# Two rows ahead of the own tiles computed on the first own tile's weights; prefix order and chunkwise outputs rearranged

## What was changed

1. `narrow` and `last_rows` go. A copy of the last two rows of `hT` is kept (`last2`), and in the first own tile each ly, mg and mp weight group, while in its slot, is also used for the two columns (`before_cols`, `before_projections`); ScalarE and VectorE finish these columns there. The ten loads are given up: 150 are left.
2. The prefix program is split into `prefix_tile` and `last_tile`. The normalised rows of chunks 0 and 1 of the tile after next are made at the end of a tile, not inside the following one; `lru_exps` is split in two (`lru_exps`, `lru_roots`) with other work between; several evictions and convolutions are reordered; GpSimd's eight conversions come in four pairs.
3. Outputs by chunk: the last normalisation of the FFN is done for each chunk of 128 rows, not for all four at once.
4. In every own tile the last half projection is put behind the first full chunk of the output projection.

```diff
 # TensorE
-        def narrow(ti, kind, n_cols, per, *srcs):
...
+        def before_cols(ti, m, *parts):
+            b = ssd_bank(("e2", ti, m), ("e2_r", ti, m))
+            pe.wait_ge(*on("last2"))
+            for i, (w, co) in enumerate(parts):
+                for kc in range(8):
+                    mm = pe.do.matmul(bank[b][:, 2 * i:2 * i + 2], w[:, kc, co:co + 128], last2[:, kc, :], start=(kc == 0), stop=(kc == 7))
+            mm.then_inc(*up("p_mix", "e2", ti, m))
+
+        def before_projections(ti, q, w):
+            if q == 0:
+                take(1, ("mp2", ti), ("mp2_r", ti))
+                pe.wait_ge(*on("yT_c", ti - 1, 3))
+                pe.wait_ge(*on("y_b2", ti))
+            for m in (2 * q, 2 * q + 1):
+                for k, act2 in ((0, y_a2), (1, y_b2)):
+                    for kc in range(8):
+                        mm = pe.do.matmul(bank[1][:, (8 * k + m) * 2:(8 * k + m) * 2 + 2], ...)
...
-        def prefix_tile(ti, mode):
+        def prefix_tile(ti):
...
-            B_T(ti, 6)
+            B_T(ti, 7)
             lx_ahead(ti, 0)
+            norm_T(1, nx, 1, 6)
             ri(ti, 2)
-            norm_T(1, nx, 0, 6)
+            norm_T(1, nx, 2, 7)
             ri(ti, 3)
-            for j in range(1, NJ):
-                norm_T(1, nx, j, (6, 7, 4, 5)[j])
+            norm_T(1, nx, 3, 4)
...
+            ri(nx, 1)
+            norm_T(1, nx + 1, 0, 6)
...
 # TensorE, last_tile (was prefix_tile in mode "H")
-                narrow(ti, "ly", 8, 1, last)
...
-            narrow(ti, "mg", 16, 2, last, last)
 # TensorE, own_tile
                 if ti == F0 and h == 1:
-                    last_rows(ti - 1)
+                    y_T(ti - 1, 3)
...
             gates(ti, 0, gw, 0)
+            if ti == F0:
+                before_cols(ti, 0, (yw, 0), (yw, 128), (gw, 0), (gw, 256))
...
             projections(ti, 1, w0, 2)
+            if ti == F0:
+                before_projections(ti, 0, w0)
...
-            for a in range(2):
-                for m in (6, 7):
-                    half_projections(ti, m, a, pw, (3 if a == 0 else 1) - m % 2)
-            w_out(ti)
+            for a, m in ((0, 6), (0, 7), (1, 6)):
+                half_projections(ti, m, a, pw, (3 if a == 0 else 1) - m % 2)
...
+            for j in wo_chunks(ti):
+                w_out(ti, j, w0, w1)
+                if j == 0:
+                    half_projections(ti, 7, 1, pw, 0)
 # ScalarE, own_tile
             gates_out(ti, 0)
+            if i_f == 0:
+                before_out(ti, 0)
...
+                    if h == 1:
+                        act.wait_ge(*on("dn_s", ti, j))
+                        rstd(S_D + j, R_DN + j, 1, C_EPS, "a_ffn", "dn_r", ti, j)
...
-            act.wait_ge(*on("dn_s", ti))
-            rstd(S_D, R_DN, NJ, C_EPS, "a_ffn", "dn_r", ti)
 # VectorE, prefix_tile
             lru_scan(ti, 0)
-            for j in range(NJ):
-                norm_h(1, nx, j)
+            norm_h(1, nx, 2)
+            norm_h(1, nx, 3)
...
+            decays(nx)
+            norm_h(1, nx + 1, 0)
+            norm_h(1, nx + 1, 1)
 # VectorE, own_tile
-            for j in DOWN_J:
+            for i, j in enumerate(DOWN_J):
                 dve.wait_ge(*on("dn_q", ti, 1, j))
+                TT(stat[:, S_D + j:S_D + j + 1], stat[:, Q_D + j:Q_D + j + 1], stat[:, Q_D + NJ + j:Q_D + NJ + j + 1], ALU.add).then_inc(*up("v_ffn", "dn_s", ti, j))
                 TT(dw1(j), bank[4 + j], rowb[:, R_PN2 + 512:R_PN2 + 1024], ALU.mult).then_inc(*up("v_ffn", "dn_w", ti, 1, j))
...
+                if i > 0:
+                    down_out(ti, DOWN_J[i - 1])
+            down_out(ti, DOWN_J[-1])
 # GpSimd
                 if mode == "S":
                     before_s(ti + 1)
+                    lru_keep(ti, 0)
+                    convert(2)
+                    lru_keep(ti, 1)
+                    before_l(ti + 1)
+                    convert(2)
+                    lru_keep(ti, 2)
+                    convert(2)
+                    lru_keep(ti, 3)
+                    convert(2)
+                    continue
+                pool.wait_ge(*on("nm_c", 1, ti, NJ - 1))
+                pool.do.tensor_copy(out=last2[:, :, :], in_=hT_of(ti)[:, :, T - 2:T]).then_inc(*up("g_mix", "last2"))
```

More of the change, by code:

```diff
@@ L171, in build_program @@
     merged2 = sb("merged2", [128, 8, 2], BF16)
+    last2 = sb("last2", [128, 8, 2], BF16)
     ly2 = sb("ly2", [128, 8, 2], F32)
@@ L548, in half_projections, with w_out @@
             mm.then_inc(*up("p_mix", "mp", ti, m, a))
[L550 to L565, removed]
+        def w_out(ti, j, w0, w1):
+            pe.wait_ge(*on("mg_add", ti, 7, 1 if j in (2, 3) else 0))
+            if j in (2, 3):
+                pe.wait_ge(*on("mg_add", ti, 6, 1))
+            for h, w in ((0, w0), (1, w1)):
+                b = 2 * wo_pr(ti, j) + h
+                take(b, ("wo", ti, j, h), ("wo_y", ti, j))
+                for kc in range(8):
+                    if j == HALO:
+                        mm = pe.do.matmul(bank[b][0:2, :], merged2[:, kc, :], w[:, kc, :], start=(kc == 0), stop=(kc == 7))
+                    else:
+                        mm = pe.do.matmul(bank[b], mergedT[:, kc, j * 128:(j + 1) * 128], w[:, kc, :], start=(kc == 0), stop=(kc == 7))
+            mm.then_inc(*up("p_mix", "wo", ti, j))
         def xb_kept(ti, i):
@@ L573, in lx_kept @@
             lx_pair(ti, p, kept("lx", p // 2), 0)
-        def narrow(ti, kind, n_cols, per, *srcs):
[L577 to L586, removed]
+        def before_cols(ti, m, *parts):
[12 more added lines that the diff above has]
+                for k, act2 in ((0, y_a2), (1, y_b2)):
                     for kc in range(8):
-                        mm = pe.do.matmul(bank[b][:, col * 2:col * 2 + 2], w[:, kc, co:co + 128], act2[:, kc, :], start=(kc == 0), stop=(kc == 7))
-                mm.then_inc(*up("p_mix", kind + "2", ti, g))
-                tally.same(("w_free", k), (kind + "2", ti, g))
+                        mm = pe.do.matmul(bank[1][:, (8 * k + m) * 2:(8 * k + m) * 2 + 2], w[:, kc, 256 * k + (m % 2) * 128:256 * k + (m % 2) * 128 + 128],
+                                          act2[:, kc, :], start=(kc == 0), stop=(kc == 7))
+            mm.then_inc(*up("p_mix", "mp2", ti, q))
         def lx_ahead(ti, p):
@@ L632, in prefix_tile, with last_tile @@
             xs_T(ti, 3, 5)
[L633 to L639, removed]
+            dt_in(nx, 4)
             xb_kept(nx, 1)
             state_in(ti, 0)
+            ri(ti, 6)
             lx_ahead(ti, 2)
+            ri(ti, 7)
             xb_kept(nx, 2)
+            xb_kept(nx, 3)
+            decays(nx, 2)
+            xb_kept(nx, 4)
+            ri(nx, 0)
+            lx_ahead(ti, 3)
+            xb_kept(nx, 5)
+            ri(nx, 1)
+            norm_T(1, nx + 1, 0, 6)
+        def last_tile(ti):
+            nx = ti + 1
+            B_T(ti, 7)
+            lx_ahead(ti, 0)
+            norm_T(1, nx, 1, 6)
+            ri(ti, 2)
+            norm_T(1, nx, 2, 7)
+            ri(ti, 3)
+            norm_T(1, nx, 3, 4)
+            xs_T(ti, 0, 4)
+            xs_T(ti, 1, 5)
+            lx_ahead(ti, 1)
+            ri(ti, 4)
+            ri(ti, 5)
+            xs_T(ti, 2, 4)
+            xs_T(ti, 3, 5)
+            for h in range(2):
+                k, w = weights(ti, "z", h)
+                z_chunk(ti, 3, h, k, w, 6 + h)
+            sums(ti, 4)
+            state_in(ti, 0)
             ri(ti, 6)
             ri(ti, 7)
-            xb_kept(nx, 3)
-            if mode == "H":
-                last = hT_of(ti)[:, :, T - 2:T]
-                narrow(ti, "ly", 8, 1, last)
[L652 to L659, removed]
             front(ti, 3)
@@ L745, in own_tile @@
                 gates(ti, r + 1, gw, 0)
-                tally.same(("w_free", gk), ("mg", ti, r + 1))
+                if ti == F0:
+                    co = (r + 1) % 2 * 128
+                    before_cols(ti, r + 1, (yw, 2 * co), (yw, 2 * co + 128), (gw, co), (gw, 256 + co))
+                    tally.same(("w_free", yk), ("e2", ti, r + 1))
+                tally.same(("w_free", gk), ("e2", ti, r + 1) if ti == F0 else ("mg", ti, r + 1))
                 y_off(ti, r + 1)
@@ L755, in own_tile @@
             gates(ti, 5, w2, 1)
-            tally.same(("w_free", k2), ("mg", ti, 5))
+            if ti == F0:
+                before_cols(ti, 4, (w2, 0), (w2, 256), (w2, 128), (w2, 384))
+            tally.same(("w_free", k2), ("e2", ti, 4) if ti == F0 else ("mg", ti, 5))
             k3, w3 = weights(ti, "mg", 3)
             gates(ti, 6, w3, 2)
+            ssd_k[0] |= 3
             y_T(ti, 3)
             gates(ti, 7, w3, 0)
-            tally.same(("w_free", k3), ("mg", ti, 7))
+            if ti == F0:
+                before_cols(ti, 6, (w3, 0), (w3, 256), (w3, 128), (w3, 384))
+            tally.same(("w_free", k3), ("e2", ti, 6) if ti == F0 else ("mg", ti, 7))
             pe.wait_ge(*on("yT_c", ti, 3))
@@ L766, in own_tile @@
```

(244 more changed lines are left out.)

32 lines of the change are left out of this document (4 added, 28 removed).

## What the kernel has to compute

```python
h = rmsnorm(x, mix_pre_norm)
u_z, u_xbc, u_dt, u_ly, u_lx, u_g = split(h @ w_in)
y_a = ssd_mixer(u_z, u_xbc, u_dt, ...)    # causal conv, chunked scan, gated norm
y_b = rglru_mixer(u_ly, u_lx, ...)        # gelu(u_ly) * scan(gates(conv(u_lx)))
g = sigmoid(u_g + gate_b)                 # two gates per channel
merged = g[a] * (y_a @ w_proj_ssm) + g[b] * (y_b @ w_proj_lru)
x = x + rmsnorm(merged @ w_out)
up = causal_dwconv3(rmsnorm(x) @ w_ffn_up)   # looks two rows back
f = (gelu(up_gate) * up_value) @ w_ffn_down
x = x + rmsnorm(f)
```

## Baseline

| | |
|---|---|
| time, median of 3 | 1774.19 us |
| profiled execution, its own time | 1768.42 us |
| its span, slowest core | 1766.8 us |
| PE / PEld busy | 1461.3 us (83%) / 759.2 us (43%) |
| DVE / ACT busy | 1301.1 us (74%) / 1104.4 us (63%) |
| POOL busy | 140.5 us (8%) |
| chain that ended last | PE 52%, ACT 17%, issue 16%, DVE 12%, DMA 2%, POOL 1% |
| HBM read / written | 274.67 MB / 47.19 MB |
| weight-slot loads | 160 of 1 MB |

### One profiled run, no edit

One profiled execution on the slowest core, in us unless ns is written; L12 is line 12 of the kernel. 1 busy time (PEld: TensorE's weight loads), 2 busy tenths in 40 slices (PEclk: granted clock), 3 DMA queues, 4 the chain that ended last, 5 costly groups with the idle time before them and its releaser, 6 DMA issues.

```text
span 1766.8 us, 26932 instructions; the slowest of 8 cores (1759.8 to 1766.8 us)
## 1 busy us (share of the span) xinstructions
PE 1461.3 (83%) x8830; PEld 759.2 (43%) x8830; DVE 1301.1 (74%) x1987; ACT 1104.4 (63%) x2051; POOL 140.5 (8%) x229
## 2 busy tenths in 40 slices
PE   3665657654798989999889899998989998898997
PEld 2232323222354457744445544444554444445443
DVE  2776868777489658838995795789659758975982
ACT  2868778685379555525993654489466537963641
POOL 5021121201000100000001000000100000000000
PEclk9877777876799999999999999999999999999998
DMA  9999999999622423354225245522424551234332
GB/s 208 122 242 110 140 109 140 133 147 196 217 94 98 153 111 127 138 190 167 96 73 190 98 189 181 177 98 89 171 97 164 194 191 49 113 131 162 144 149 90
DMA packets 81966, 251.21 MB, mean 142 GB/s; under 512 B 5666, under 2 KB 52130, under 8 KB 60452
## 3 DMA queue, kind: packets, MB, share of 16 engines
q1 hardware_dynamic: 33988, 210.66, 33.8%
q0 software_dynamic: 47840, 38.83, 20.7%
HBM read 274.67 MB, written 47.19 MB: 182 GB/s over the span
## 4 chain that ended last, share of the span: by engine, by line
PE 52%; ACT 17%; issue 16%; DVE 12%; DMA 2%; POOL 1%; ACTq 0%; DVEq 0%; SPq 0%; POOLq 0%
PE ps_pair L361 16%; PE ps_pair L690 15%; PE ps_pair L811 8%; ACT s_gen L842 5%; DVE s_gen L1278 4%; PE ps_pair L445 3%; PE ps_pair L687 3%; ACT s_junk L842 2%; PE ps_pair L562 2%; ACT L842 2%; DVE s_gen L1275 2%; DVE s_ssm_state L1275 1%; ACT s_xcb L842 1%; DVE s_ybuf L1275 1%; DVE s_x_tok L1278 1%
## 5 line engine op out<-in xcount | busy, mean ns | idle before, releaser
L1278 DVE SCALAR_TENSOR_TENSOR s_gen<-ps_pair,s_cvec,s_gen 128x509 f32<-128x509 f32 (+2 forms) x720 | 486.3, 741 | 62.5 <-ACT s_edge L842 59.8
L361 PE MATMUL ps_pair<-s_hT,s_slot 128*128 128x512 bf16 (+1 forms) x1664 | 377.1, 384 | 21.9 <-ACT s_gen L842 8.8
L842 ACT ACTIVATE s_gen<-ps_pair,s_cvec 128x512 f32<-128x512 f32 x304 | 219.5, 773 | 171.4 <-PE ps_pair L690 67.8
L690 PE MATMUL ps_pair<-s_hT,s_slot 128*128 128x512 bf16 (+1 forms) x1296 | 258.4, 362 | 12.7 <-ACT s_hT L842 12.7
L361 PEld LDWEIGHTS ps_pair<-s_hT,s_slot 128*128 128x128 bf16 x1664 | 160.5, 99 | 225.2 <-issue 49.9
L690 PEld LDWEIGHTS ps_pair<-s_hT,s_slot 128*128 128x128 bf16 x1296 | 128.4, 99 | 140.3 <-issue 13.6
L811 PE MATMUL ps_pair<-s_slot,s_regA 128*128 128x512 bf16 x768 | 169.8, 379 | 5.8 <-DVE s_gen L1278 4.8
L842 ACT ACTIVATE s_junk<-ps_pair 128x512 bf16<-128x512 f32 (+2 forms) x49 | 36.4, 743 | 172.7 <-PE ps_pair L562 89.5
L842 ACT ACT_TABLE_LOAD x91 | 116.8, 1283 | 38.6 <-DVE s_gen L1278 13.4
L842 ACT ACTIVATE s_gen<-s_gen,s_cst 128x512 f32<-128x512 f32 x192 | 136.1, 774 | 0.4
L361 PE MATMUL ps_pair<-s_regB,s_slot 128*128 128x512 bf16 (+2 forms) x576 | 129.2, 377 | 8.2 <-DVE s_ssm_state L1275 3.0
(11 more groups left out here) (199 smaller groups left out, 2038.2 us busy)
## 6 DMA issues: line engine op xcount, KB each, us to landing
s_slot<-wscr SPq DMA_DIRECT2D x160, 1024.0 KB, 6.1
s_x_tok<-x SPq DMA_DIRECT2D x36, 512.0 KB, 9.0
wscr<-w_up POOLq DMA_DIRECT2D x12, 1024.0 KB, 89.4
out<-s_x_tok SPq DMA_DIRECT2D x16, 512.0 KB, 3.1
wscr<-w_down POOLq DMA_DIRECT2D x6, 1024.0 KB, 99.3
s_gen<-x SPq DMA_DIRECT2D x12, 512.0 KB, 5.9
s_slot<-w_in POOLq DMA_DIRECT2D x4, 1024.0 KB, 39.1
wscr<-w_in POOLq DMA_DIRECT2D x4, 1024.0 KB, 61.6
```

The source lines that it names most:

```text
L361: mm = pe.do.matmul(out, w[:, kc, co:co + 128], act_T[:, kc, cs], start=(kc == 0), stop=(kc == 7))
L690: mm = pe.do.matmul(pair[pr][:, k, ts], w[:, kc, co:co + 128], hT[:, kc, ts], start=(kc == 0), stop=(kc == 7))
L842: return act.do.activation(out=out, in_=in_, func=func, **kw)
L1278: return dve.do.scalar_tensor_tensor(out=out, in0=a, scalar=s, in1=b, op0=op0, op1=op1)
```

## Timing with the edit

The kernel now needs 1.3% less time.

The changed kernel took 1751.2 us; its ratio to the kernel before is 0.9871, 95% interval 0.9854 to 0.9888, which is 22.9 us of 1774.12. (In half of the executions of the changed kernel one die ran at a lower granted clock and the time was longer; such executions are left out of all comparisons.) The two profiled executions took 1768.42 and 1751.21 us with spans of 1766.8 and 1749.5 us, so they show 17.3 us of it; the execution profiled before was 5.7 us under the median of its fellows, 1774.12 us.

The account below looks back on a forecast made before the run. It took weight slots to bound the stretch before the first own tile, ScalarE and VectorE that tile, and latency between engines the prefix. Terms -15 + 8 - 8 - 5 - 4 = -24 us gave 1750 us, between 1733 and 1765.

Parts of the forecast that it names:

- The slot waits go: Between prefix and first own tile: without ten loads both TensorE waits for weight slots, 10.62 and 6.60 us, go; minus 15 us.
- The two rows return in the first own tile: First own tile: 320 narrow matmuls, 10 us of TensorE, and some twenty small ScalarE operations move there; plus 8 us.
- The prefix order: Prefix tiles, where no engine is full: less latency between engines, 2 to 3 us in each of three to four; minus 8 us.
- moving two normalisations to the tile's end shortens the chain from scan to transposed rows: Prefix tiles: the mechanism claimed for the prefix order's minus 8 us, 2 to 3 us per tile.
- The way to lose that the prediction named: Prefix order adds 6 us of waiting in each of four tiles, extra columns stall first own tile's banks: 1782 us; slower 0.07.
- The end: After the last chunk: only two of six output operations remain behind it, table load of 1.28 us in old chain; minus 5 us.
- The tile boundaries: Output by chunk saves some 1 to 2 us at each of three tile boundaries; minus 4 us.
- The sum: Whole kernel: -15 + 8 - 8 - 5 - 4 = -24 us, that is 1750 us.

## Review

### Why the prediction was right

Forecast was 1750 us between 1733 and 1765, faster with 0.88; 1751.2 us was measured. The main cause is the ten weight loads of 1 MB that are gone. TensorE waited twice for them at the start of the first own tile, 10.62 and 6.60 us. The stage from the H tile's last scan to the first z matmul fell from 64.4 to 48.4 us. With the two rows' new place alone in the kernel before it was 49.0 us, and with the ten loads put back into the changed kernel, without the matmuls that belong to them, 63.8 us. With these loads back and GpSimd's conversions of the weights kept in the changed kernel's order, the kernel took 1772.1 us: nearly the whole gain was gone. Point by point:

- **The slot waits go, minus 15 us.** Right: minus 16.0 us. As forecast, VectorE's convolutions then set the pace, one xb pair each 4.2 to 5.0 us. The two waits do not have the same reason: during the first, GpSimd's conversions held 55.1% of the DMA engines' time and the loads 47.6%; ahead of the second, from 464.0 to 468.7 us, the engines were idle (share 0.00), and the load started only when the narrow matmuls had freed its slot.
- **The two rows return in the first own tile, plus 8 us.** Right: from z to the FFN's first matmul the traces have 165.6 us before and 173.7 us after, and 173.5 us with that part alone.
- **The prefix order, minus 8 us.** The size was near (the H tile's last scan started 6.5 us earlier), but by luck: the mechanism was wrong. The step that failed is "moving two normalisations to the tile's end shortens the chain from scan to transposed rows". The step from a tile's first to its second scan pair, where they had stood, grew from 18.1 to 20.5 us in the second tile and from 18.3 to 20.0 us in the third, and the step from a tile's last pair to the next tile's first, where they went, grew too (26.3 to 28.0 and 26.3 to 26.7 us). The gain came between the third and the fourth pair (26.3 to 16.6 and 24.1 to 16.4 us), and with the last two gate matmuls behind the xb pairs again the kernel took 1759.1 us and the H tile began 8.1 us later; that is about half of the shorter step, and the other half was not isolated. The H tile began 11.4 us earlier in all, and 4.8 us of it were lost again: it took 57.4 us from first scan to last, where it had taken 52.5. The way to lose that the prediction named, 6 us more of waiting in each of four tiles, came in part in this tile only; the second and third took 91.5 and 96.6 us from first scan to first scan before, 85.9 and 91.0 after.
- **The end, minus 5 us.** Right in kind, the size was over: 12.3 us from the last matmul to the end became 9.1. With the two rows and their ten loads as before and the rest of the change kept, the output by chunk with it, it is also 9.1 us.
- **The tile boundaries, minus 4 us.** Hardly there: from the last down projection matmul to the next tile's first z matmul the traces have 21.5 to 21.7 and 21.05 us, 0.4 to 0.6 us less at each of three boundaries instead of 1 to 2. From the first own tile's FFN to the last matmul the changed kernel is 0.35 us slower in all.
- **The sum.** It added the terms as if they were independent, and this was wrong in a way that the total hides. The two rows' part alone gave 8.3 us (ratio 0.9953), all the rest alone 3.5 us (0.9980), both together 22.9 us. With the rest alone nothing was left of the prefix's gain (the H tile's last scan at 423.7 us, against 420.9 before and 414.4 with the whole change), since the second tile already began 9.4 us later than with the whole change. The ten loads' places in the plan also set the order of GpSimd's conversions, and in this order GpSimd stood idle for 16.04 us before one of its issues; a copy behind it, which the chain runs through, came at 149.4 us instead of 139.7. An edit confirms it on the kernel with the ten loads put back: with the conversions in the changed kernel's order, its second tile began at 179.1 us instead of 186.8. But then the stage with the ten loads grew, to 70.4 us, while more of the conversions ran beside them (48.4% of the DMA engines' time, 23.2% before; a load of 1 MB landed after 16.0 us, 10.2 before); that the conversions lengthen it is argued from these numbers, not tested. On the mean of this kernel's cores the H tile's last scan came 5.2 us earlier than in the kernel before, and z only 0.7 us. So giving up the loads both ends the slot waits and lets the new order count in the end time. That the sum came out right is so because the change did both.

The Trainium skill, in "DMA: Bandwidth & Descriptors", section "Queues, rings and completion order", says that each DMA engine takes turns between the queues that have work for it, packet by packet. The trace fits it, without showing single turns: in the stage with the ten loads back and the conversions in the changed order, loads and conversions held 52.8% and 48.4% of the engines' time.

The stages account for the 17.3 us between the two profiled spans: -6.5 - 16.0 + 8.0 + 0.4 - 3.2. The other 5.6 us up to the 22.9 us between the medians lie in what the profiled execution before was faster than its fellows; no trace shows where.

### What to carry to other kernels

When a few rows need weights that the main work loads anyway, let them ride on that load: 320 narrow matmuls and their small operations cost 8 us, ten loads through four slots that the main work also needs cost 16. Before counting on an earlier start of a stage, look at what sets its length: here a stage of loads beside a background stream of conversions took back half or more of the time saved ahead of it. And when a plan of loads changes, look for whatever else takes its order from that plan.

### What was not expected of the hardware

GpSimd stood still before some of the transfers that it issues, for up to 16 us, and work behind them on the same engine waited. GpSimd by time in the first tile of the changed kernel (in brackets the idle time before):

```profile
129.06 0.84 POOL L1810 DMA_DIRECT2D wscr<-p_a  x1 [0.67 <-POOL s_hc_l L1813]
129.85 0.91 POOL L1810 DMA_DIRECT2D wscr<-p_b  x1
138.22 0.83 POOL L1810 DMA_DIRECT2D wscr<-p_a  x1 [7.46 <-issue]
138.96 0.96 POOL L1810 DMA_DIRECT2D wscr<-p_b  x1
139.70 0.52 POOL L1851 COPY s_lru_h<-s_gen 128x1 f32<-128x1 f32 x2
```

And with the ten loads put back for one matmul each, in whose plan the same groups are converted in another order:

```profile
128.16 0.84 POOL L1822 DMA_DIRECT2D wscr<-p_a  x1 [0.67 <-POOL s_hc_l L1825]
128.95 0.91 POOL L1822 DMA_DIRECT2D wscr<-p_b  x1
129.69 1.03 POOL L1822 DMA_DIRECT2D wscr<-p_a  x1
146.56 0.83 POOL L1822 DMA_DIRECT2D wscr<-p_b  x1 [15.84 <-issue]
147.30 0.40 POOL L1863 COPY s_lru_h<-s_gen 128x1 f32<-128x1 f32 x2
```

With the two rows and their loads as before in the changed kernel, in that same order of conversions:

```profile
148.63 0.83 POOL L1794 DMA_DIRECT2D wscr<-p_b  x1 [16.04 <-issue]
149.37 0.39 POOL L1835 COPY s_lru_h<-s_gen 128x1 f32<-128x1 f32 x2
```

In the first two, an issue takes 0.8 to 1.0 us, but some wait 7.46 or 15.84 us, and the copy of the scan's state behind them came at 139.70 and 147.30 us. The fourth pair of scans followed at 153.0 and 160.5 us, and the next tile at 180.1 and 186.8 us. In both kernels the chain that ended last runs through these issues and the copy. With the conversions in the changed kernel's order again, the next tile came at 179.1 us. That GpSimd waited for room in a full queue is my reading of these idle stretches, for which the profile names no other engine; why one order of the same groups waits longer than the other was not tried.
